# A decoder step on one core: masks between row copies, and search steps moved into the state-space stage

## The diff under test

Four things are edited; the arithmetic of the search stays the same.

1. `masks` is split into `mask_values` (threshold, recount) and `mask_row(h, s)` (one `drop_mask`). In group 1 they no longer stand ahead of `means` and the row copies: after `means` come row copy 0, `mask_values`, mask 0, row copy 1, mask 1, and so on.
2. The steps of group 2 are dealt out anew: 23 instead of 24 beside the chunks, 8 instead of 7 in the row phase. In group 3 the row phase has 4 steps instead of 8, and 3 instead of 4 stand around the sample tokens (1 before `turned_out`, 2 after it).
3. Seven steps of the search of group 2 go into `ssd_prompt`. ScalarE counts all four rows there, rows 0 and 1 after the squares of a pair's first chunk, rows 2 and 3 after those of its second. VectorE settles a step and makes the next candidate at the beginning of a pair.
4. `ssd_sample` keeps three steps, `score_sample` has two instead of four. `threshold` corrects all four rows now, since ScalarE has counted all of them.

```diff
-LATE = 24
+WITH_STATE = 7
+LATE = 26
...
-    t.update({n: a.sb(n, [P, SHARE], I32) for n in ("lo16", "hi16")})
+    t.update({n: a.sb(n, [P, GROUP], I32) for n in ("lo16", "hi16")})
...
-        BESIDE = {1: [0, 0] + [3] * 10 + [1, 0], 2: [0] * 4 + [2] * 6 + [3] * 4, 3: [0] * 7 + [2, 1, 2, 2, 1, 2, 2]}
-        ROWS = {1: [0, 0, 0, 0], 2: [3, 2, 2, 0], 3: [2, 2, 2, 2]}
+        BESIDE = {1: [0, 0] + [3] * 10 + [1, 0], 2: [0] * 4 + [3, 3, 3, 3, 2, 2, 2, 2, 2, 1], 3: [0] * 7 + [2, 1, 2, 2, 1, 2, 2]}
+        ROWS = {1: [0, 0, 0, 0], 2: [3, 3, 2, 0], 3: [1, 1, 1, 1]}
...
-                if g == 1:
-                    masks(h)
                 if g + 1 < NG:
                     means(g + 1, P, (g + 2) * GROUP)
                 for s in range(GROUP):
                     row_out(g * GROUP + s, s, P)
+                    if g == 1:
+                        if s == 0:
+                            mask_values(h)
+                        mask_row(h, s)
                     if g:
                         steps(h, *steps_rows(g, s))
...
-            steps(NG - 2, last, last + 2)
+            steps(NG - 2, last, last + 1)
             turned_out(NG, DEC, 1)
-            steps(NG - 2, last + 2, last + 4)
+            steps(NG - 2, last + 1, last + 3)
...
# ssd_prompt, ScalarE
+            def count(i):
+                s.activation(hits[i][:, 0:search_keys(i)], row_of(i), ACT.Sign, bias=cand[:, i:i + 1].bitcast(F32), scale=-1.0, accum_out=cnt[:, i:i + 1])
...
                     squares(c, b)
+                    if b == 0:
+                        s.wait_ge(cand_ok, j + 1)
+                    count(2 * b)
+                    count(2 * b + 1)
+                s.drain().then_inc(acnt_ok, 1)
...
# ssd_prompt, VectorE
+            def candidate(k):
+                v.scalar_tensor_tensor(cand[:], ub[:], bits_i[:, ds(STEP + k, 1)], xb[:], ALU.bitwise_or, ALU.bitwise_xor)
+                v.drain().then_inc(cand_ok, 1)
+
+            def settle(k):
+                v.wait_ge(acnt_ok, k + 1)
+                v.tensor_tensor(took[:], cnt[:], lim[:], ALU.is_le)
+                v.drain()
+                v.scalar_tensor_tensor(ub[:], took[:], bits_i[:, ds(BITS + 1 + STEP + k, 1)], ub[:], ALU.logical_shift_left, ALU.bitwise_or)
+                v.drain()
+
             scale(0, 0)
+            for i in range(MINE):
+                v.memset(lim[:, i:i + 1], float(search_keys(i) - 2 * TOPK))
+            candidate(0)
             chunk(0, 0, True, False)
             chunk(0, 1, False, False)
             with v.Fori(1, NC // 2 - 1) as j:
+                settle(j - 1)
+                candidate(j)
                 for b in range(2):
                     chunk(j, b, False, False)
             chunk(NC // 2 - 1, 0, False, False)
+            settle(NC // 2 - 2)
+            for i in range(MINE):
+                v.memset(lim[:, i:i + 1], float(search_keys(i) - TOPK))
             chunk(NC // 2 - 1, 1, False, True)
...
# score_sample, threshold
-                mine = slice(MINE, GROUP)
+                mine = slice(0, GROUP)
...
-                count(range(MINE, GROUP), ALU.is_gt)
+                count(range(GROUP), ALU.is_gt)
```

More of the change, by code:

```diff
@@ L537, in steps, with mask_values @@
                     v.drain()
-            def masks(h):
+            def mask_values(h):
                 mine = slice(by_scalar(h)[0], GROUP)
@@ L569, in masks, with mask_row @@
                 v.drain()
[L570 to L573, removed]
+            def mask_row(h, s):
+                n = keys(h, s)
+                drop_mask(v, row_of(h, s), cand[:, s:s + 1].bitcast(F32), need[:, s:s + 1], low[:, s:s + 1],
+                          eq[:, 0:n], cum[:, 0:n], bc(zero[:], [P, n])).then_inc(mask_ok, 1)
             means(0, P, GROUP)
@@ L585, in _ @@
                     if g == 3:
-                        masks(h - 1)
+                        mask_values(h - 1)
+                        for s in range(GROUP):
+                            mask_row(h - 1, s)
                     if h:
@@ L645, in _ @@
             v.drain().then_inc(d_conv, 1)
-            assert last + 4 == LATE
+            assert last + 3 == LATE - WITH_STATE
         @block.scalar
@@ L739, in _ @@
             last = sum(BESIDE[NG - 1]) + sum(ROWS[NG - 1])
-            steps(NG - 2, last, last + 2)
-            steps(NG - 2, last + 2, last + 4)
+            steps(NG - 2, last, last + 3)
             n = NG * GROUP
@@ L882, in _, with search_keys @@
             mm.then_inc(d_turned, 1)
+def search_keys(i):
+    return GW * (NG - 2) + P * (i + 1)
 def ssd_prompt(nc, io, keep):
@@ L938, in ssd_prompt, with row_of @@
         fin_t, fin_c, fin_out = a.sem("fin_t"), a.sem("fin_c"), a.sem("fin_out")
+        cand_ok, acnt_ok = a.sem("cand_ok"), a.sem("acnt_ok")
+        sc, U, bits_i, ub, xb, cand, took, lo16, hi16, cnt, lim, need, low, zero = (keep["se"][n] for n in SEARCH)
+        hits = [U[:, n * (MASKN // 2):(n + 1) * (MASKN // 2)].bitcast(BF16) for n in range(GROUP)]
+        STEP = LATE - WITH_STATE
         block = a.block()
+        def row_of(i):
+            at = sum(search_keys(n) for n in range(i))
+            return sc[:, at:at + search_keys(i)]
         @block.sync
@@ L1261 @@
 FIRST_KEYS = 5
-def search_keys(i):
-    return GW * (NG - 2) + P * (i + 1)
 def store_states(sp, io, keep, n):
```

## The computation

```
q, k, v, q_idx, k_idx, w_idx, z, xbc, dt_raw = project(xn, w_in)
s = einsum('bthd,bsd->bths', q_idx, k_idx) * (IDX_DIM ** -0.5)
score = einsum('bths,bth->bts', relu(s), w_idx) * (IDX_HEADS ** -0.5)
score = where(admissible, score, -inf)
_, idx = top_k(score, 256)
...
xbc_act = silu(causal_conv(xbc))                  # x, B, C
y_off  = C . h_in * exp(acs);   h = h * decay + state(B, x)   # chunk by chunk
y = (y_diag + y_off + d_skip * x) * silu(z);   y = rmsnorm(y) per group of 256
```

## Baseline

| stage | from - to, us | PE busy | DVE busy | ACT busy | granted clock |
|---|---|---|---|---|---|
| project | 0 - 759 | 641.43 | 424.79 | 289.31 | 0.94 |
| ssd_prompt | 759 - 936.6 | 142.75 | 127.38 | 51.17 | 0.81 |
| ssd_sample | 936.6 - 974.7 | 21.24 | 25.32 | 15.78 | 0.68 |
| score_sample | 974.7 - 1067.4 | 54.82 | 62.55 | 45.03 | 0.79 |
| all after | 1067.4 - 3289.2 | 1833.32 | 986.84 | 635.23 | 0.91 |
| span | 3289.2 | 2693.6 (82%) | 1626.9 (49%) | 1036.5 (32%) | |

### One profiled run, no edit

One profiled execution on the slowest core, in us unless ns is written; L12 is line 12 of the kernel. 1 busy time (PEld: TensorE's weight loads), 2 busy tenths in 40 slices (PEclk: granted clock), 3 DMA queues, 4 the chain that ended last, 5 costly groups with the idle time before them and its releaser, 6 DMA issues. The chain is left out here.

```text
span 3289.2 us, 42132 instructions
## 1 busy us (share of the span) xinstructions
PE 2693.6 (82%) x13682; PEld 1292.4 (39%) x13683; DVE 1626.9 (49%) x3741; ACT 1036.5 (32%) x1887; POOL 815.2 (25%) x940
## 2 busy tenths in 40 slices
PE   7998987966965656777895779995999999999960
PEld 3444333333542334554664544442333333333320
DVE  1146577786766688888873334544111111111126
ACT  1123353573234579874663310010000000000002
POOL 1404031123450333323423400001122121221226
PEclk9999998987877878888997889997999999999985
DMA  6010101012341211100006845543887678787758
GB/s 212 30 49 32 56 13 64 10 37 67 106 131 50 60 31 37 37 27 14 17 14 204 242 124 187 182 133 115 302 299 263 228 259 299 277 288 265 259 186 338
DMA packets 242716, 456.02 MB, mean 139 GB/s; under 512 B 41420, under 2 KB 97214, under 8 KB 242574
## 3 DMA queue, kind: packets, MB, share of 16 engines
q1 hardware_dynamic: 199070, 334.50, 29.7%
q0 software_dynamic: 27872, 89.48, 8.8%
q10 hardware_dynamic: 15632, 30.29, 2.4%
HBM read 368.53 MB, written 85.65 MB: 138 GB/s over the span
## 5 line engine op out<-in xcount | busy, mean ns | idle before, releaser
L784 PE MATMUL pj_cm<-pj_xT,pj_w 128*64 128x512 f32 (+1 forms) x1216 | 397.0, 601 | 8.4 <-ACT pj_xst L682 5.8
L3099 DVE TENSOR_TENSOR ex_hid<-ex_sg,ex_pgu 128x256 f32<-128x256 f32 x83 | 34.9, 421 | 586.5 <-ACT ex_sg L3059 586.5
L3128 PE MATMUL ex_pgu<-pre_down_wgu,ex_xT 128*64 128x512 f32 x1312 | 293.1, 599 | 13.3 <-DVE ex_xT L3095 13.3
L3128 PE MATMUL ex_pgu<-ex_wgu,ex_xT 128*64 128x512 f32 x1344 | 297.7, 595 | 0.4 <-issue 0.4
L784 PEld LDWEIGHTS pj_cm<-pj_xT,pj_w 128*64 128x64 f32 (+1 forms) x1216 | 153.8, 164 | 244.0 <-issue 230.7
L2273 PE MATMUL ap_SB<-keep_kT,ap_qs 64*128 64x512 f32 (+3 forms) x640 | 163.0, 615 | 51.7 <-DVE ap_m L2199 42.5
L2285 PE MATMUL ap_TB<-keep_const,ap_L 128*128 128x128 f32 x1088 | 167.8, 296 | 45.3 <-ACT ap_PT L2021 42.5
L2021 ACT ACTIVATE ap_PT<-ap_TB 128x512 f32<-128x512 f32 (+3 forms) x320 | 154.7, 530 | 150.9 <-PE ap_TB L2285 149.8
L2296 PE MATMUL ap_OB<-ap_PT,keep_V 128*64 128x128 f32 x2176 | 156.4, 305 | 46.6 <-ACT ap_PT L2021 46.6
L3051 POOL DMA_INDIRECT ex_xg<-xn,ex_cur x168 | 161.1, 959 | 104.3 <-issue 104.3
L2285 PEld LDWEIGHTS ap_TB<-keep_const,ap_L 128*128 128x128 f32 x1088 | 124.5, 148 | 149.4 <-issue 63.5
(11 more groups left out here) (557 smaller groups left out, 4508.2 us busy)
## 6 DMA issues: line engine op xcount, KB each, us to landing
pre_down_wgu<-in_w_gate SPq DMA_DIRECT2D x16, 2048.0 KB, 9.0
pre_down_wgu<-in_w_up SPq DMA_DIRECT2D x16, 2048.0 KB, 14.8
pre_down_wd<-in_w_down SPq DMA_DIRECT2D x16, 2048.0 KB, 9.4
ex_wgu<-in_w_gate SPq DMA_DIRECT2D x16, 2048.0 KB, 9.3
ex_wgu<-in_w_up SPq DMA_DIRECT2D x16, 2048.0 KB, 14.8
ex_wd<-in_w_down SPq DMA_DIRECT2D x16, 2048.0 KB, 9.6
yslot<-ex_y ACTq DMA_DIRECT2D x166, 128.0 KB, 6.5
pj_x<-in_x_prompt SPq DMA_DIRECT2D x16, 512.0 KB, 4.8
```

Of the source, the lines that this page charges most:

```text
L784: mm = pe.matmul(cm[u % 2][cols * n:cols * n + cols, 0:width_], w[:, k, c0:c0 + cols], xT[:, k, 0:width_], start=(k == 0), stop=(k == KD - 1))
L3128: mm = pe.matmul(pgu[BR * t:BR * t + BR, :], xT[:, k, :, :], wgu[par][:, k, :, 256 * t:256 * t + 256], start=(k == 0), stop=(k == KD - 1))
```

## A guess before measuring

TensorE was taken as nearest bound overall, VectorE as the state-space loop's bound. Terms -3.6, +3.1, -13.1, -15 and +33.8 sum to +5.2; added to the median 3298.2 this gives 3303 us, range 3284 to 3317.

## Timing with the edit

Run time stayed within half a per cent, up by 0.45%.

The changed kernel takes 3306.37 us (median of 11 runs, 3300.54 to 3313.46); the kernel before, over 11 runs, 3292.28 (3287.48 to 3303.41). The ratio is 1.0045, interval [1.0033, 1.0057]: 0.45% slower, 11 to 19 us, about 14.8 (the two medians differ by 14.1). With more runs the median of before has moved from 3298.22 to 3292.28. So the forecast of 3303 misses the time by only 3.4 us, but its difference of +5.2 misses the measured one by 9: that the time came so close is partly luck.

What follows compares the result with a forecast made beforehand.

Steps and rivals of the forecast that it cites:

- rival A: State-space loop: TensorE's clock falls in every pair, 25.67 us a pair, stage +43.7, total +15.1, 3313 us; chance 0.24.
- group 1, masks between row copies: Row phase of group 1: masks no longer ahead of the mean, TensorE idles less, turned copy at 336.3 for 340.01; -3.6 us.
- group 2, new deal: Group 2: one step fewer in the chunk phase is hidden (0), one more in the row phase costs +3.1 us.
- group 3 and tail: End of the project stage: fewer steps, mean 10.2 us earlier, TensorE's next run at 726.2 against 739.33; -13.1 us.
- state-space stage: Prompt's loop with seven added steps: VectorE stalls 5.22 us in each of six pairs, plus 2.5 outside; +33.8 us.
- scoring stage: Scoring the sample: two steps fewer, threshold starts earlier, the last copy then waits for TensorE's sum; -15 us.
- Rival B: State-space loop: idle time swallows the stall, 20.75 us a pair, stage +14.2, total -14.4, 3284 us; chance 0.23.
- Rival C: End of the project stage: nothing saved there, -13.1 becomes 0, total 3316 us; chance 0.08.

## Looking back

### Why the prediction was right or wrong

The direction of the sum was right, and the range holds the time. But the measured difference (+14.8) is not the forecast's (+5.2): it lies at rival A's (+15.1), which had a chance of 0.24. That too is partly chance: A's pair of 25.67 was not reached, and 2.6 us of the difference are attributed to no stage. By the steps:

| step | said | measured |
|---|---|---|
| group 1, masks between row copies | -3.6 | -4.2 to -4.8 (traces of seven kernels) |
| group 2, new deal | +3.1 | -0.5 to +0.7 (traces of seven kernels) |
| group 3 and tail | -13.1 | -10.0 to -13.1 (traces of seven kernels) |
| state-space stage | +33.8 | +40.7 |
| scoring stage | -15 | -14.8 |

*State-space stage: the right mechanism, its size too small.* The stall itself was worked out well: 5.46 for 5.22, and with the settling moved a pair lost 4.5 of its 6.2 us. The term that was mis-sized is the rest of a pair, 25.02 - 5.46 = 19.56, which the prediction kept at 18.80. Two things make it, by VectorE's waits. The prediction had the counts of rows 0 and 1 lie beside VectorE's chunk and so put them at nothing in a pair; they hold up ScalarE's copy of x, and VectorE waits 0.5 for it. And it argued that the idle time behind the lower clock is not lifted by a stalled VectorE. It gets a little worse: in the stall TensorE does its next turns and then waits 2.10 to 2.11 us, as it had waited 2.12 in the earlier trace rows, and the clock falls in every pair, where it fell in every second; VectorE's wait for TensorE grows by 0.4 a pair. That is the mechanism of rival A, but by these waits only a small part of the 1.67 by which A's pair lay above the forecast's. What lies outside the pairs is 40.7 - 6 x 6.22 = 3.4 for 2.5. "HAM oscillation" in the Trainium skill's page "TensorE: Matmul & The Clock Gate", cited ahead for a loop whose every turn begins at the lower clock, was borne out as to the clock: 0.72 over the loop, a fall in every pair.

*Group 2: a step of the prediction was wrong.* It said that the chunk phase is covered by VectorE's wait of 6.14 us for ScalarE's squares. But the squares stand on ScalarE behind the SiLU of a convolution that VectorE itself makes behind its last steps. So VectorE waited for work that it had made late. The rows are ScalarE's SiLU ahead of the squares, before and, behind the dots, in the change:

```profile
493.15 1.15 ACT L687 ACTIVATE pj_act<-pj_act 128x512 f32<-128x512 f32 x2 [5.33 <-DVE pj_act L473]
...
487.18 0.63 ACT L693 ACTIVATE pj_act<-pj_act 128x512 f32<-128x512 f32 x1 [4.26 <-POOL pj_act L423]
```

With 1 step instead of 3 at the last chunk GpSimd's convolution is the late one, the mean comes 2.4 us earlier against group 1's turned copy, and that pays for the step that the row phase gets.

*Group 3 and tail.* From the end of the last z (707.00 + 7.13 = 714.13) to the sample's run (724.80) are 10.7 us; the prediction's chain gives 726.2 - 715.41 = 10.8. But z itself ended only 1.3 us earlier than before, although the two groups ahead had saved 4.6: part of that was lost in group 3's chunk phase. In six traces with the same list in this stage the stage ends between 741.7 and 745.0, so a term of this kind is good to some 2 us.

*Scoring.* The threshold starts 23.7 us into the stage instead of 42.65, and what comes last is TensorE's sum, as said; the stage's end follows the copy by 2.1 us instead of 4.2, between the two bounds.

Rival B is refuted in place (25.0 a pair, not 20.75), though moving the settling gives nearly that figure: 20.5 and 19.9. Rival C is refuted: the project stage saved 14.0, where the forecast had 13.6.

### What to carry to other kernels

A search step whose counts run on another engine cost this loop 6.2 us a turn where it was asked for at once, and 1.1 to 1.7 where it was asked for half a turn later: look for the distance between an issue and the place that waits for it. A wait for another engine is cover only if that engine isn't itself waiting, a few instructions back, for the one that waits; follow the releaser one step more. Where a stall on the bounding engine makes TensorE wait as long as it does where the trace already shows the clock to fall, expect a fall in every turn, but price it by what the bounding engine then waits (0.4 us a turn more here), not by the slowest turn in the trace. And count what an engine does behind the work that it takes on: the counts cost 0.5 a turn through ScalarE's next copy.

### What the runs showed of the hardware

Filling one wait of TensorE moved the fall of the clock to the next (the products behind a wait of 3.66 us ran at the lower clock, 0.79 over the pairs); with both filled it was 0.89. And VectorE's elementwise work stretches where GpSimd's long product runs beside it; in the changed kernel's timeline the same add took 2.18 us beside GpSimd's 1.90 and 0.69 a chunk later:

```profile
846.34 1.90 POOL L1013 TENSOR_TENSOR sp_tridA<-keep_const,keep_dA 128x1024 f32<-128x1024 f32 x1
846.61 2.18 DVE L1186 TENSOR_TENSOR sp_y<-sp_y,sp_xD 128x512 f32<-128x512 f32 x1
...
855.57 0.69 DVE L1186 TENSOR_TENSOR sp_y<-sp_y,sp_xD 128x512 f32<-128x512 f32 x1
```

The Trainium skill's page "SBUF — State Buffer" (section "SBUF: two separate sides") says that the port pair which the two engines share is held for a whole instruction, and that a VectorE operation with two inputs in SBUF, as this add has, then blocks beside a GpSimd operation that reads SBUF. The trace agrees: the add ends at 848.79, 0.55 after GpSimd's product at 848.24, which is a little less than its own 0.69. The run with both fillings shows how a gain in this loop comes back smaller by it: what TensorE did earlier moved GpSimd's product onto VectorE's output products (2.51 for 0.88).
